# Norm factors applied behind the products and attention by pairs of heads, in an encoder layer on one core

**Profiler page.** One profiled execution on the slowest core, in us unless ns is written; L12 is line 12 of the kernel. 1 busy time (PEld: TensorE's weight loads), 2 busy tenths in 40 slices (PEclk: granted clock), 3 DMA queues, 4 the chain that ended last, 5 costly groups with the idle time before them and its releaser, 6 DMA issues.

```text
span 806.2 us, 11266 instructions
## 1 busy us (share of the span) xinstructions
PE 688.0 (85%) x3926; PEld 458.8 (57%) x3926; DVE 393.7 (49%) x814; ACT 259.8 (32%) x493; POOL 147.3 (18%) x116
## 2 busy tenths in 40 slices
PE   2899999999899999999846997888687788769875
PEld 2888876865487677888744553444344344435432
DVE  3682786499967466578865321221211221121217
ACT  4616777536566468121110110110101011101014
POOL 4253442029013321000002100010000010000032
PEclk9999999999999799999955999999999999999988
DMA  6812110300696002223296999999999999999968
GB/s 191 239 53 60 51 28 1 111 1 27 243 232 152 1 1 101 83 104 132 79 390 240 421 417 421 420 419 418 420 420 421 421 419 419 419 420 420 415 236 340
DMA packets 60325, 197.61 MB, mean 245 GB/s; under 512 B 8192, under 2 KB 21632, under 8 KB 50048
## 3 DMA queue, kind: packets, MB, share of 16 engines
q1 hardware_dynamic: 47264, 162.53, 52.8%
q0 software_dynamic: 4896, 17.83, 5.8%
q10 hardware_dynamic: 8128, 16.78, 5.5%
HBM read 169.86 MB, written 27.26 MB: 245 GB/s over the span
## 4 chain that ended last, share of the span: by engine, by line
PE 48%; SPq 18%; DMA 16%; DVE 12%; issue 3%; ACT 2%; POOL 1%; ACTq 0%; POOLq 0%; DVEq 0%
PE bank L651 13%; SPq L445 10%; DMA ring<-in_w_up 10%; PE bank L806 8%; SPq L451 6%; PE bank L856 5%; PE bank L694 4%; PE bank L713 4%; DMA mix<-in_w_up 3%; PE bank L881 3%; PE bank L703 2%; PE bank L614 2%; DVE ring L1448 2%; PE bank L769 2%; PE bank L832 1%
## 5 line engine op out<-in xcount | busy, mean ns | idle before, releaser
L856 PE MATMUL bank<-ring,tmp 128*64 128x256 f32 x896 | 117.7, 423 | 37.9 <-DMA ring<-in_w_up 36.9
L856 PEld LDWEIGHTS bank<-ring,tmp 128*64 128x64 f32 x896 | 70.3, 152 | 89.9 <-issue 36.1
L1150 ACT ACTIVATE rope<-bank 64x256 f32<-64x256 f32 x40 | 15.1, 378 | 211.3 <-PE bank L856 211.3
L651 PE MATMUL bank<-u_high,w_high 128*128 128x256 f32 (+3 forms) x224 | 79.3, 354 | 3.4 <-DVE u_low L1317 3.0
L1586 DVE SCALAR_TENSOR_TENSOR rope<-rope,bank 64x256 f32<-64x256 f32 x40 | 16.6, 415 | 131.5 <-ACT rope L1150 130.9
L651 PE MATMUL bank<-u_low,w_high 128*128 128x256 f32 (+3 forms) x224 | 76.3, 341 | 0.0
L651 PE MATMUL bank<-u_high,w_low 128*128 128x256 f32 (+3 forms) x224 | 76.2, 340 | 0.0
L1596 DVE COPY rope<-bank 128x128 f32<-128x128 f32 x40 | 11.7, 292 | 122.2 <-PE bank L867 122.2
L856 PE MATMUL bank<-mix,tmp 128*64 128x256 f32 x384 | 50.3, 423 | 20.7 <-DMA mix<-in_w_up 20.7
L856 PEld LDWEIGHTS bank<-mix,tmp 128*64 128x64 f32 x384 | 30.2, 152 | 43.3 <-issue 17.4
L881 PE MATMUL bank<-ring,rope 128*64 128x512 f32 x224 | 54.2, 605 | 0.2 <-DMA ring<-in_w_down 0.2
(11 more groups left out here) (259 smaller groups left out, 1179.3 us busy)
## 6 DMA issues: line engine op xcount, KB each, us to landing
ring<-in_w_up SPq DMA_DIRECT2D x28, 1024.0 KB, 25.7
ring<-in_w_down SPq DMA_DIRECT2D x28, 1024.0 KB, 26.3
ring<-in_w_gate SPq DMA_DIRECT2D x28, 1024.0 KB, 22.9
mix<-in_w_gate SPq DMA_DIRECT2D x12, 1024.0 KB, 22.4
mix<-in_w_up SPq DMA_DIRECT2D x12, 1024.0 KB, 25.9
mix<-in_w_down SPq DMA_DIRECT2D x12, 1024.0 KB, 26.9
expert_rows<-mix ACTq DMA_DIRECT2D x80, 128.0 KB, 7.1
expert_rows<-ring SPq DMA_DIRECT2D x1, 7168.0 KB, 45.1
```

Source lines behind the costliest of these rows:

```text
L651: last = pe.matmul(psum[u % ZB][0:m, 0:tn], w[:, t % W_RING, k, 0:m], x[:, k, t0:t0 + tn], start=(k == 0 and p == 0), stop=(k == DC - 1 an ...
L856: last = pe.matmul(psum[q][t * WB:(t + 1) * WB, 0:F], xT[:, j, c, q * WB:(q + 1) * WB], w[:, (t * DC + c) * F:(t * DC + c + 1) * F], start ...
```

**Old kernel.**

| what | before |
| --- | --- |
| median of 3 executions | 813.78 us (806.08 to 817.9) |
| the profiled execution: its time, and its span in the profile | 808.01 us, 806.2 us |
| mean granted TensorE clock | 0.938 |
| busy over the span | PE 688.0, DVE 393.7, ACT 259.8, POOL 147.3 us |
| attention on TensorE, first scores to first product of the output projection | 214.79 to 318.91 us |
| last matmul of the last step of attention begins | 314.85 us |
| the product of V in the row of the page: L713, x320 | 43.1 us |
| turns of the finished attention rows: L725, x24 | 3.7 us busy, 1.5 us idle before |
| write of zeros into the expert rows (7,168 KB), issue to landing | 45.1 us |
| DVE reciprocal of the 128 x 768 tile, L1456 | 4.96 us |

**Task.**

```python
z = rmsnorm(x, norm1) @ w_in       # split: q latent 384 | kv latent 256 | k_rope 32 | x_br 512 | g_br 512
q  = rmsnorm(q_lat, q_norm) @ w_q_up          # 8 heads of 64 + 32 (rotary)
kv = rmsnorm(kv_lat, kv_norm) @ w_kv_up       # 8 heads of 64 keys + 64 values
p  = softmax((q_nope @ k_nope.T + q_pe @ k_pe.T) * 96 ** -0.5)   # per head and block of 128 queries
att = p @ v
lru = recurrence(x_br) * gelu(g_br)
mixed = concatenate([rmsnorm(att, att_out_norm), rmsnorm(lru, lru_out_norm)])
x = x + mixed @ w_out
x = x + experts(rmsnorm(x, norm2))            # 32 experts, 2 per token; then a final rmsnorm
```

**Patch.** Three things. The 1/rms of the latents becomes a column of 128 x 1 for each block of tokens; for the queries it goes into the scale of the exponential, and only the key/value latent is still multiplied, by rows that TensorE broadcasts into PSUM. The norms of attention and branch become columns too and are applied to the output projection's result; the gain of the branch goes into the rows of w_out. Attention goes by pairs of heads, first the four blocks of the long sequence, then the two of the short one: each step's probabilities are normalised by VectorE before they are turned, and the products with V are made for a whole group, with V as the stationary 128 x 64 operand and up to 512 queries moving, the two heads of the pair on the two halves of the PSUM partitions, one block of keys after each of the steps that follow. The result has features on partitions, so the last turn is gone. One load of expert weights moves later, and so do the first loads of residual rows.

```diff
-        W_HIGH = [(part + j * D, ((j + 1) * D - 1) // TOK) for part, j in
-                  ((0, 0), (0, 1), (0, 3), (0, 4), (SLOT, 0), (SLOT, 1), (SLOT, 2), (0, 2))]
+        def freed(head):
+            return 2 * NT * (head // 2 + 1)
+        FREE = 2 * SLOT + DC * D
+        W_HIGH = [(FREE, 2 * NT)] + [(part + j * D, freed(((j + 1) * D - 1) // TOK)) for part, j in
+                                     ((0, 0), (0, 1), (0, 3), (SLOT, 0), (SLOT, 1), (SLOT, 2), (0, 2))]
...
+        prob = softm[:, 0:2048].rearrange("p (b n) -> p b n", b=4)
...
+        ROWS_AT = {W_HIGH[j][1] + 1 + (j > 0): j for j in range(LC)}
+        groups = [(pair, tiles) for pair in range(NH // 2) for tiles in (range(PROMPT // P, NT), range(PROMPT // P))]
+        steps = [(2 * pair + k, i, at) for at, (pair, tiles) in enumerate(groups) for k in range(2) for i in tiles]
+        ends = [max(n for n, step in enumerate(steps) if step[2] == at) for at in range(len(groups))]
+        SCORE_BANKS = (0, 1, 2, 7)
...
-            def latent_sums(k):
-                a, n = k // 2, k % 2
-                t0, tn = CHUNKS[n]
+            def latent_sums(a):
                 pe.wait_ge(g("sqa"), (2, 3)[a])
-                if k >= 1:
-                    pe.wait_ge(g("stc"), k)
-                last = pe.matmul(psum[4][:, 0:tn], ones, sqz[:, (0, QC)[a], t0:t0 + tn], start=True, stop=True)
+                for i in range(NT):
+                    last = pe.matmul(psum[4][:, a * NT + i:a * NT + i + 1], sqz[:, (0, QC)[a], i * P:(i + 1) * P],
+                                     ones[:, 0:1], start=(a == 0 and i == 0), stop=(a == 1 and i == NT - 1),
+                                     skip_group_check=True)
                 last.then_inc(g("statp"), 1)
+            def kv_rows():
+                pe.wait_ge(g("rqr"), 1)
+                pe.wait_ge(g("ga"), 32)
+                for i in range(NT):
+                    last = pe.matmul(psum[4 + i // 4][:, (i % 4) * P:(i % 4 + 1) * P],
+                                     lat_r[:, NT + i:NT + i + 1].to_broadcast([P, P]), ident,
+                                     start=True, stop=True)
+                last.then_inc(g("kvb"), 1)
...
             def turn(n):
                 kn = keys(steps[n][1])[1]
-                pe.wait_ge(g("pr"), n + 1)
+                pe.wait_ge(g("nrm"), n + 1)
                 if n >= 2:
                     pe.wait_ge(g("pTe"), n - 1)
                 for b in range(kn // P):
-                    last = pe.transpose(psum[3 + n % 2][:, b * P:(b + 1) * P], prob[:, n % 2, b * P:(b + 1) * P], ident)
+                    last = pe.transpose(psum[3 + n % 2][:, b * P:(b + 1) * P], prob[:, n % 4, b * P:(b + 1) * P], ident)
                 last.then_inc(g("pT"), 1)
-            def values(n):
-                h, i = steps[n]
-                k0, kn = keys(i)
-                pe.wait_ge(g("pTe"), n + 1)
-                if n >= 1:
-                    pe.wait_ge(g("pve"), n)
-                for b in range(kn // P):
-                    last = pe.matmul(psum[5][:, 0:VH], probT[:, n % 2, b * P:(b + 1) * P],
-                                     V[:, k0 // P + b, h * VH:(h + 1) * VH], start=(b == 0), stop=(b == kn // P - 1))
-                last.then_inc(g("pv"), 1)
-            def turn_att(i):
-                pe.wait_ge(g("pve"), len(steps) - NT + i + 1)
-                if i < 2:
-                    pe.wait_ge(g("lrs"), 2)
-                else:
-                    pe.wait_ge(g("atT"), i - 1)
-                for c in range(LC):
-                    last = pe.transpose(psum[6 + i % 2][:, c * P:(c + 1) * P], att[:, i, c * P:(c + 1) * P], ident)
-                last.then_inc(g("atp"), 1)
+            def values(at, b):
+                pair, tiles = groups[at]
+                k0, kn = keys(tiles[0])
+                if b == 0:
+                    pe.wait_ge(g("pTe"), ends[at] + 1)
+                    if at >= 2:
+                        pe.wait_ge(g("atT"), at - 1)
+                    elif at == 1:
+                        pe.wait_ge(g("lrs"), 1)
+                for k in range(2):
+                    h = 2 * pair + k
+                    last = pe.matmul(psum[5 + at % 2][k * VH:(k + 1) * VH, 0:kn],
+                                     V[:, k0 // P + b, h * VH:(h + 1) * VH], turned_of(at)[:, b, k, :],
+                                     start=(b == 0), stop=(b == kn // P - 1))
+                if b == kn // P - 1:
+                    last.then_inc(g("pv"), 1)
+            def branch_sums():
+                pe.wait_ge(g("lsq"), 2 * LC - 1)
+                for i in range(NT):
+                    last = pe.matmul(psum[6][:, i:i + 1], xb[:, 0, i * P:(i + 1) * P], ones[:, 0:1], start=(i == 0),
+                                     stop=(i == NT - 1), skip_group_check=True)
+                last.then_inc(g("lst"), 1)
             pe.wait_ge(g("ropeq"), 8)
             pe.wait_ge(g("kpe"), 1)
             scores(0)
             pe.wait_ge(g("upe"), len(ups))
             scores(1)
...
             for n in range(len(steps)):
-                if n + 2 < len(steps):
-                    scores(n + 2)
+                if n + 3 < len(steps):
+                    scores(n + 3)
                 turn(n)
-                if n >= 1:
-                    values(n - 1)
-                if n - 3 >= len(steps) - NT:
-                    turn_att(n - 3 - (len(steps) - NT))
-            values(len(steps) - 1)
-            for i in range(NT - 3, NT):
-                turn_att(i)
+                if n == 2:
+                    branch_sums()
+                for at in range(len(groups)):
+                    if 0 <= n - ends[at] - 1 < blocks_of(at):
+                        values(at, n - ends[at] - 1)
+            for at in range(len(groups)):
+                for b in range(blocks_of(at)):
+                    if ends[at] + 1 + b >= len(steps):
+                        values(at, b)
+            def square_sums():
+                pe.wait_ge(g("asq"), len(groups))
+                pe.wait_ge(g("aqs"), len(groups) - 2)
+                for i in range(NT):
+                    last = pe.matmul(psum[0][:, i:i + 1], att_ssq[:, i * P:(i + 1) * P], ones[:, 0:1], start=(i == 0),
+                                     stop=(i == NT - 1), skip_group_check=True)
+                last.then_inc(g("asp"), 1)
...
-            po.wait_ge(g("zn"), QC + KVC)
             po.memset(zeros, 0.0).then_inc(g("zero"), 1)
             def split_rows(j):
-                po.wait_ge(g("sc"), NT * (W_HIGH[j][1] + 1))
+                po.wait_ge(g("sc"), W_HIGH[j][1])
                 raw = wout[:, j, :]
+                link(po.tensor_scalar(raw, raw, col("lru_norm", j - LC), None, ALU.mult))
                 po.tensor_copy(wo_high[j], raw).then_inc(g("woh"), 1)
                 po.wait_ge(g("woh"), j - LC + 1)
                 po.tensor_tensor(wo_low[j], raw, wo_high[j].bitcast(f32), ALU.subtract).then_inc(g("wop"), 1)
             def split_branch(c):
-                po.wait_ge(g("sc"), NT * (LC + c + 1))
-                po.wait_ge(g("ln"), c + 1)
+                po.wait_ge(g("sc"), freed(LC + c))
                 po.tensor_copy(gg_high[c], gg[:, c, :]).then_inc(g("ggh"), 1)
                 po.wait_ge(g("ggh"), c + 1)
                 po.tensor_tensor(gg_low[c], gg[:, c, :], gg_high[c].bitcast(f32), ALU.subtract).then_inc(g("ggl"), 1)
...
+            split_rows(LC)
+            split_rows(LC + 1)
+            add_heads(2)
+            add_heads(3)
+            split_rows(LC + 2)
+            split_rows(LC + 3)
+            add_heads(4)
+            split_branch(0)
+            split_branch(1)
+            add_heads(5)
+            add_heads(6)
+            split_branch(2)
+            split_branch(3)
+            add_heads(7)
...
-            sp.wait_ge(g("pv"), len(steps))
-            load_part(3, 3, 1)
+            sp.wait_ge(g("pv"), len(groups))
+            load_res(0)
+            load_res(1)
             load_part(3, 3, 2)
...
             sp.wait_ge(g("xg1"), 16)
             load_part(3, 3, 0)
+            load_part(3, 3, 1)
...
                 kn = keys(steps[n][1])[1]
                 k = n % 4
                 ac.wait_ge(g("mxd"), n + 1)
-                if n >= 2:
-                    ac.wait_ge(g("pT"), n - 1)
                 if n >= 4:
-                    ac.wait_ge(g("pve"), n - 3)
-                ac.activation(prob[:, n % 2, 0:kn], psum[n % 3][:, 0:kn], ACT.Exp, bias=nm[:, k:k + 1], scale=SCALE,
+                    ac.wait_ge(g("pT"), n - 3)
+                ac.activation(prob[:, n % 4, 0:kn], psum[SCORE_BANKS[n % 4]][:, 0:kn], ACT.Exp, bias=nm[:, k:k + 1],
+                              scale=q_scale[:, steps[n][1]:steps[n][1] + 1],
                               accum_out=rs[:, k:k + 1]).then_inc(g("pr"), 1)
             def pt_out(n):
-                kn = keys(steps[n][1])[1]
+                h, i, at = steps[n]
+                kn = keys(i)[1]
```

(192 more changed lines are left out.)

87 lines of the change are left out of this document (47 added, 40 removed).

**Predicted.** TensorE was taken to set the attention's pace. Gains of 25 us less 13 us taken back gave 12 us net, the clock perhaps 2 more, so from 811 us to 797 us, range 783 to 811.

**Outcome.** The kernel now needs 1.4% more time.

The changed kernel takes 819.93 us (median, 818.95 to 822.29), the kernel before in the same comparison 811.57 us (803.83 to 817.9). The ratio is 1.0142, with an interval of 1.0102 to 1.0182: a little slower, where a gain of some 2% was forecast. The profiled execution took 818.83 us with a span of 817.0 us and a mean granted clock of 0.931. Busy are PE 684.0, DVE 387.7, ACT 260.3 and POOL 161.4 us.

The account below looks back on a forecast made before the run.

Parts of the forecast that it names:

- The products with V cheaper by 3.7 us for a pair of heads, 15 us in all: Attention on TensorE: a large group's products with V fall from 6.7 to 3.7 us, small ones from 1.6 to 0.9.
- Reciprocal gone 3 us, sums by ones 3 us, last turns 4 us: Before attention, the 4.96 us full-tile reciprocal counts 3 us and sums by ones 3; dropped last turns save 4.
- Zeros, 3 us taken back: Attention: first high rows wait for the write of zeros (45.1 us), which may hold ScalarE; 3 us lost.
- GpSimd's last splits, 2 us taken back: End of attention: GpSimd's last two splits come after the last scores, costing 2 us.
- VectorE 0.4 us more a step, 6 us taken back: Attention: VectorE normalises 512 columns instead of scaling 64, about 0.65 + 0.4 us a step beside row splits; 6 us lost.
- The clock might give 2 us: TensorE's clock, 0.82 for a while, may give 2 us more beyond the net gain.
- A 1 MB load into the full DMA stage, 2 us: A 1 MB expert load moves into the stage where DMA is full, costing 2 us.
- The way to the other side, VectorE with GpSimd at 2.1 us a step, ending at 818 us: Attention: VectorE beside GpSimd becomes the bound, no faster than before, with waits 818 us; slower given chance 0.07.

**Why the prediction was wrong.**

The main cause of the measured 8.4 us of loss (819.93 against 811.57): the change put two new waits between engines ahead of TensorE, and the prediction had named both and priced them far too low, at 3 and 2 us. ScalarE must wait for the 45 us write of zeros in the middle of the attention, and GpSimd must wait for the last squares before it splits the branch parts that the output projection needs first. With the zeros in another piece of memory alone the kernel took 812.67 us, 7.3 less; with GpSimd's two tasks exchanged alone 811.96 us, 8.0 less. Either one makes up nearly the whole loss. More of the gain was spent in a third place, the row splits of the output projection in steps in which VectorE has no room, and some of the gain that was counted was never there.

- *The products with V cheaper by 3.7 us for a pair of heads, 15 us in all.* Right in kind, too large in size. They take 5.2 in place of 8.3 us, and the step around them lost some of that: a pair is 19.4 us of TensorE where it was 22.0, so 2.6 us, 10 us in all. Two matmuls of 512 columns on the two halves took 1.01 us, not the 0.94 of the experts' products, from which the forecast took its price, and two of 256 columns 0.58, not 0.45.
- *Reciprocal gone 3 us, sums by ones 3 us, last turns 4 us.* No row of the kernel before gave the first two, and they were mostly not there: the scores start 1.2 us earlier, and the first turn of probabilities at 218.08 in place of 219.12 us. The reciprocal ran from 212.81 us beside TensorE, which was busy with the products up to its first scores at 214.79 us. The column sums need 12 small matmuls, 1.26 us for the branch, where the full rows took 1.36. The last holds: from the start of the last scores to the projection it is 6.9 us (311.39 to 318.24) where it was 10.6 (308.30 to 318.91).
- *Zeros, 3 us taken back.* Here the step named the right wait and under-sized it: the hold was 7.8 us on TensorE. The profile gave 45.1 us from issue to landing; the moment of the issue was not held against the time of the step that needs the place. It is issued at 204.35 us and lands at 248.9, and the step would have begun near 242.
- *GpSimd's last splits, 2 us taken back.* Counted as two splits behind the last scores. In fact they came after an addition that waits for the last groups' squares: 13.13 us idle, 3.95 us of TensorE's waits and 3.65 us of slower matmuls behind them, in all 7.6 us of the projection. This is the term that was most wrong, and the order of GpSimd's calls in the diff showed it.
- *VectorE 0.4 us more a step, 6 us taken back.* The 0.4 us was right: the scaling of 64 columns took 0.28 us, the normalisation of 512 takes 0.49 us alone and 0.69 in the mean. What it was added to was not: 0.65 is VectorE's busy share of the quiet stretch (16.25 of 25 us), not its time in a step. The operations of a step came to 1.19 us in the mean before and are 1.63 now, and TensorE's mean step is 1.61 (19.4 us by 12), so VectorE had nothing over even in the mean, row splits left out. And the mean of a step was the wrong measure. TensorE's steps had been 1.5 to 2.2 us long; now those without a product with V are 1.30 or 0.87 us, and in them VectorE with 1.44 or 1.17 us is the pace. Whatever else falls there stops TensorE. With the four row splits moved to steps that have a product with V the attention took 92.8 us, where it took 98.5 with the splits as they were (on another chip), although the last split then held TensorE 2.07 us at the end.
- *The clock might give 2 us.* It went the other way. Up to the last scores the mean granted clock was 0.95 before and 0.90 after; the holds of 6.81, 2.51 and 1.88 us each had a stretch at 1.2 GHz behind them. With the splits moved, the clock was 1.00 up to the last hold, at 302 us.
- *A 1 MB load into the full DMA stage, 2 us.* Consistent: the experts took 1.9 us longer (406.0 to 407.8), but 0.9 to 3.2 us over the runs, and it was not tried alone.
- *The way to the other side, VectorE with GpSimd at 2.1 us a step, ending at 818 us.* The time was near by luck. No row gives the 2.1 us, a step of VectorE is 1.63 us in the mean, and the mechanism was only a part of it: with both waits gone, the splits moved and the normalisation in full, the kernel took 799.41 us, 0.977 of the 817.36 us that the kernel before took on the same chip. That is near the forecast 797 us, but by other sums and against a slower kernel before.

What stays open: the projection remained 2 us longer than before (83.4 against 81.3) in the kernels with GpSimd's order mended, of which 1.26 us are the sums of squares. Of GpSimd's order, half of the price is idle time and half the clock; of the write of zeros, what went with it is idle time alone, and other holds kept the clock low. Both waits removed and nothing else was not run.

**What to carry to other kernels.**

When work on the pacing engine is made cheaper and bunched, look at its shortest step, not at the mean: every other engine must fit that one, and its extra jobs belong in the long ones. Moving a job moves its collisions too: look at what the other engines do in the new place, at the end of the stage above all. For each new reuse of memory, write down when the last reader or the DMA out of it ends and when the new writer comes; a write of 45 us can hold a step that comes 38 us after its issue. And an engine that is idle is not free if its next task waits in order behind one that comes late: put first what is ready and needed first.

**What was not expected of the hardware.**

- One VectorE operation of 128x512 between tiles in SBUF took 0.49 us alone and up to 2.65 us beside a TENSOR_TENSOR of GpSimd, whose end it outlasted by 0.28 us; in the form with a row sum 0.75 us at all times, and an operation with two SBUF inputs 1.27 us alone and 1.99 beside GpSimd.
- Short waits were dear: 2.26 and 1.69 us of idle TensorE at the start of the projection were followed by matmuls at half speed, and the stage lost 7.6 us by them, 3.65 of these in busy time. With those waits gone the same stretch ran at the full clock.
- The kernel before spread over 805.2 to 818.2 us in 25 executions on one chip, and its mean granted clock goes with its time: 0.939 to 0.949 in the executions under 808 us, 0.925 to 0.933 in those over 816. The changed kernel stayed between 818.8 and 822.3, always at 0.927 to 0.931.
